# Logits ahead of the turn of the probabilities, and two convolution tiles between the first turns

## The diff under test

In the stream of TensorE, each head's logits (from head 2 on) stand ahead of the turn of the head two before it, and the tiles 2 and 3 of h stand behind the turns of heads 0 and 1. VectorE masks a head's logits before it copies the turned probabilities of the head two before it. ScalarE makes head 2's exponential behind head 0's copy, copies the last convolution products after head 3's exponential, and makes the convolution's high parts at head 5 (before: head 3); VectorE makes its low parts at head 5 (before: head 4). At head 6 ScalarE makes the high parts of two chunks of w_out. GpSimd makes the low part of chunk 6 of w_out ahead of the convolution.

```diff
--- before.py
+++ after.py
@@ -680,7 +680,7 @@
                     pe.matmul(D[i % 2][:, n], qi_lo[:, i, :], ki_hl[:, n], start=False, stop=True
                               ).then_inc(dots_ready, 1)
 
-            def conv_input(kind):
+            def conv_input(kind, tiles):
 
                 if kind == "c":
                     pe.wait_ge(conv_x_loaded, 16)
@@ -690,7 +690,7 @@
                     pe.wait_ge(proj_out, UNIT["v7"] + 1)
                 for i in range(4):
                     pe.wait_ge(w_loaded[RAW_SLOT[AT[kind, i]]], 16 * RAW_TURN[AT[kind, i]])
-                for c in range(CT):
+                for c in tiles:
                     for k in range(KT):
                         weight = raw_of(AT[kind, k // 2])[:, k % 2 * AW + c * P:k % 2 * AW + (c + 1) * P]
                         mm = pe.matmul(conv_tile(c + (CT if kind == "h" else 0)), weight, conv_x[:, k, :],
@@ -828,12 +828,14 @@
 
             logits(0)
             logits(1)
-            conv_input("c")
-            conv_input("h")
+            conv_input("c", range(CT))
+            conv_input("h", range(0, 2))
             for h in range(HEADS):
-                turn_probs(h)
                 if h + 2 < HEADS:
                     logits(h + 2)
+                turn_probs(h)
+                if h < 2:
+                    conv_input("h", range(h + 2, h + 3))
                 if h >= 2:
                     values(h // 2 - 1, h % 2)
                 if h == HEADS - 2:
@@ -1080,17 +1082,16 @@
             exponentials(0)
             exponentials(1)
             highs(AT["wo", 6] + 1)
-            conv_copy(2)
-            copy_probs(0)
-            highs(AT["wo", 7] + 1)
-            for h in range(1, HEADS):
+            for h in range(HEADS):
                 copy_probs(h)
-                if h + 1 < HEADS:
-                    exponentials(h + 1)
-                if h == 3:
+                if h + 2 < HEADS:
+                    exponentials(h + 2)
+                if h == 1:
+                    conv_copy(2)
+                if h == 5:
                     convolution_high()
-                elif h != 4:
-                    highs(AT["wo", 7] + h + 1 if h < 3 else AT["wo", 2] + h - 4)
+                elif h not in (0, 4):
+                    highs(AT["wo", 7] + h if h < 4 else AT["wo", 2] + h - 4)
             act.wait_ge(rinv_spread, 1)
             act.activation(rinv_turned[:], ps[:, 1, :].rearrange("p (c s) -> p c s", s=P), ACT.Copy).then_inc(rinv_copied, 1)
             highs(FIRST_GU + 2)
@@ -1195,7 +1196,7 @@
             pool.wait_ge(above_found, 1)
             pool.tensor_scalar(unselected[:], mask[:], -1.0, PENALTY, ALU.add, ALU.mult).then_inc(unselected_ready, 1)
 
-
+            lows(AT["wo", 6] + 1)
             pool.wait_ge(par_loaded, 32)
             tap = lambda t: chan[:, t * CT:(t + 1) * CT][:, :, None].to_broadcast([P, CT, P])
             u = gated[:, 0:CT, :]
@@ -1209,7 +1210,6 @@
             pool.tensor_tensor(conv[:], conv[:], gate_b[:], ALU.mult).then_inc(conv_done, 1)
             pool.wait_ge(conv_done, 1)
             pool.tensor_tensor(tapped[:], conv[:], conv[:], ALU.mult).then_inc(squared, 1)
-            lows(AT["wo", 6] + 1)
             pool.wait_ge(squared, 1)
             link(pool.tensor_tensor(tapped[:, 0:2, :], tapped[:, 0:2, :], tapped[:, 2:4, :], ALU.add))
             pool.tensor_tensor(tapped[:, 0, :], tapped[:, 0, :], tapped[:, 1, :], ALU.add).then_inc(conv_folded, 1)
@@ -1374,10 +1374,10 @@
                     dve.tensor_scalar(c_ms, ps[:, 1, 0:1], 1.0 / AW, EPS, ALU.mult, ALU.add).then_inc(conv_mul, 1)
                     dve.wait_ge(p_ready, HEADS)
                     dve.reciprocal(rinv, rsum).then_inc(rinv_ready, 1)
-                copy_probs(h)
                 if h + 2 < HEADS:
                     mask_logits(h + 2)
-                if h == 4:
+                copy_probs(h)
+                if h == 5:
                     for c in range(CT):
                         dve.wait_ge(conv_hi, c + 1)
                         dve.scalar_tensor_tensor(mix_lo[:, CT + c, :], conv[:, c, :], chan[:, 16 + c:17 + c],
```

## The program it belongs to

```python
u = gate_c * h                                  # gate_c, h, gate_b: columns of x @ w_in
conv_out = gate_b * causal_depthwise_conv3(u)   # 512 channels
# attention: 8 heads x 64; of 1024 keys the 256 with the highest index score are kept
logits = einsum(q, k_sel) * HEAD_DIM ** -0.5
p = softmax(where(valid, logits, -inf))
out = einsum(p, v_sel)
mixed = concatenate([rms_norm(out, g[:512]), rms_norm(conv_out, g[512:])])
x = layer_norm(alpha * x + mixed @ w_out)
gate, up = split(x @ w_gate_up)                 # 2816 each
x = layer_norm(alpha * x + (silu(gate) * up) @ w_down)
```

## Where the time went without the edit

| | |
|---|---|
| median of 3 runs | 301.1 us (298.62 to 314.69) |
| time of the profiled execution | 299.29 us |
| its span, slowest of 8 cores | 297.1 us (all cores: 294.6 to 297.1) |
| TensorE busy | 284.3 us, 96% |
| VectorE busy | 245.3 us, 83% |
| ScalarE busy | 173.0 us, 58% |
| GpSimd busy | 99.3 us, 33% |
| HBM read | 61.40 MB |
| chain of work that ended last | TensorE 81%, DMA 10%, VectorE 3% |

### Profiler output for the unedited kernel

How to read it: one execution, slowest core, us unless ns; L and a number is a source line. 1 busy time by engine, 2 the same in 40 slices (tenths; PEclk the granted TensorE clock), 3 DMA queues, 4 the chain that set the end, 5 groups by cost and what they waited for, 6 DMA issues and landing times.

```text
span 297.1 us, 4392 instructions; the slowest of 8 cores (294.6 to 297.1 us)
## 1 busy us (share of the span) xinstructions
PE 284.3 (96%) x1616; PEld 238.8 (80%) x1616; DVE 245.3 (83%) x372; ACT 173.0 (58%) x247; POOL 99.3 (33%) x88
## 2 busy tenths in 40 slices
PE   7899989999999999999998999999999999999991
PEld 7688976787887888888997788968888888888881
DVE  1657579799999999999947778799899888989936
ACT  3666475666555250624059879286777877777720
POOL 1026029995089964320109894600000000000000
PEclk9999999999999999999999999999999999999998
DMA  7999924203960223960069238999999999999902
GB/s 148 318 332 309 232 83 112 104 3 93 279 265 2 55 87 117 311 212 0 2 246 287 104 97 256 306 331 324 337 349 324 304 336 306 340 327 334 331 4 71
DMA packets 18757, 62.21 MB, mean 209 GB/s; under 512 B 2352, under 2 KB 2864, under 8 KB 18736
## 3 DMA queue, kind: packets, MB, share of 16 engines
q1 hardware_dynamic: 18736, 61.93, 65.5%
HBM read 61.40 MB, written 0.52 MB: 208 GB/s over the span
## 4 chain that ended last, share of the span: by engine, by line
PE 81%; DMA 10%; DVE 3%; issue 1%; POOL 1%; SPq 1%; ACT 1%; DVEq 0%; POOLq 0%; ACTq 0%
PE banks L642 26%; DMA raw<-wqi 8%; PE banks L905 7%; PE banks L909 7%; PE banks L906 7%; PE banks L593 5%; PE banks L696 5%; PE banks L595 5%; PE banks L594 5%; PE banks L791 3%; DMA raw<-opening 3%; PE banks L778 2%; PE banks L667 2%; PE banks L679 1%; PE banks L680 1%
## 5 line engine op out<-in xcount | busy, mean ns | idle before, releaser
L642 PE MATMUL banks<-w_hi,x_hi 128*128 128x512 f32 x144 | 57.5, 399 | 1.6 <-DVE x_lo L469 1.0
L642 PE MATMUL banks<-w_hi,x_lo 128*128 128x512 f32 x144 | 57.3, 398 | 0.0
L642 PE MATMUL banks<-w_lo,x_hi 128*128 128x512 f32 x144 | 56.7, 394 | 0.0
L451 ACT ACTIVATE w_hi<-raw 128x1024 fp32r<-128x1024 f32 (+1 forms) x52 | 52.7, 1052 | 5.1 <-DMA raw<-wqi 3.3
L461 DVE TENSOR_TENSOR w_lo<-raw,w_hi 128x1024 fp32r<-128x1024 f32 (+1 forms) x40 | 50.2, 1292 | 5.9 <-ACT w_hi L451 5.6
L1310 DVE TENSOR_SCALAR_CACHE_REDUCE mask<-scores,small 128x1024 bf16<-128x1024 f32 x31 | 39.6, 1278 | 1.0
L1169 POOL TENSOR_TENSOR small<-small 128x1 f32<-128x1 f32 x4 | 4.2, 1049 | 101.2 <-DVE small L1411 101.2
L905 PE MATMUL banks<-w_hi,x_hi 128*128 128x512 f32 x88 | 35.7, 406 | 0.5 <-DVE x_lo L1447 0.5
L461 POOL TENSOR_TENSOR w_lo<-raw,w_hi 128x1024 fp32r<-128x1024 f32 x12 | 29.3, 2462 | 16.3 <-ACT w_hi L451 15.3
L909 PE MATMUL banks<-w_hi,x_lo 128*128 128x512 f32 x88 | 34.8, 395 | 0.0
L906 PE MATMUL banks<-w_lo,x_hi 128*128 128x512 f32 x88 | 34.5, 392 | 0.0
(11 more groups left out here) (182 smaller groups left out, 576.1 us busy)
## 6 DMA issues: line engine op xcount, KB each, us to landing
raw<-wstream SPq DMA_DIRECT2D x58, 512.0 KB, 10.7
raw_b<-wstream SPq DMA_DIRECT2D x20, 512.0 KB, 13.0
raw_s<-wstream SPq DMA_DIRECT2D x16, 512.0 KB, 13.3
raw<-wqi SPq DMA_DIRECT2D x4, 520.0 KB, 20.0
raw<-opening SPq DMA_DIRECT2D x8, 256.0 KB, 7.1
raw_x<-xs SPq DMA_DIRECT2D x3, 512.0 KB, 15.1
raw_b<-opening SPq DMA_DIRECT2D x4, 256.0 KB, 8.6
raw_s<-xs SPq DMA_DIRECT2D x2, 512.0 KB, 12.3
```

The source lines that it names most:

```text
L451: act.activation(high, whole, ACT.Copy).then_inc(w_high, 1)
L642: mm = pe.matmul(dst, row, part, start=first, stop=last)
```

## A guess before measuring

TensorE was taken to set the pace where the change acts, with DMA full for nearly all the rest. -0.8 + 0.6 + 0.3 + 0.4 = +0.5 us on the profiled 299.29 us gave 299.8 us, range 298.0 to 302.6 us.

## Measured

Run time went up by 1.4%.

| | before | changed |
|---|---|---|
| median (6 runs each) | 299.21 us | 303.36 us |
| ratio, 95% interval | | 1.0136 [1.009, 1.0182] |
| profiled execution | 299.29 us | 302.97 us |
| its span, slowest core | 297.1 us | 300.9 us |

A forecast was written before the change was run, and what follows sets the result against it.

The forecast's parts named there:

- The hole of 0.80 us before head 2's turn would go: TensorE, first turns: its wait for the exponential before head 2's turn vanishes, 0.8 us off the path.
- The copies of the turned probabilities would collide with the later split: VectorE and ScalarE, heads 6 and 7: 0.4 to 0.8 us new wait at head 7's turn, 0.3 us at its copy.
- The block of loads would be about 3 us late: Loads at 177.95 us, behind GpSimd's three low parts that wait for the convolution's result: about 3 us later.
- 0.4 us of that lateness would not be covered: End of kernel: loads stop some 15 us before it, so most lateness is covered, 0.4 us added for the rest.
- Nothing would happen between the last turn and the feed-forward: Stage of the mix, after head 7's turn and copy: the prediction's sum has no term for it.
- The slow case that was named: Last blocks of the feed-forward: the 3 us of late loads reach them in full, 303 us, the strongest way to slower.

## Afterwards

### Why the prediction was wrong

The forecast was 299.8 us (298.0 to 302.6 us), a change too small to see; measured were 303.36 us, 1.4% slower.

**Main cause.** With two convolution tiles between the first turns, the convolution is made later, and it is split into high and low parts two heads later on ScalarE and one head later on VectorE. GpSimd makes its three low parts of w_out only behind that: from 173.83 us for 9.05 us, in place of from 170.48 us for 7.07 us. That hurts in two ways. First, GpSimd and VectorE now work side by side through the mix. An add of VectorE that takes 0.29 us took 2.50 us, because GpSimd had started its own operation 0.07 us earlier; TensorE waited 1.86 us for it and then ran, on four of the eight cores, 3.7 us at its lower clock (granted 0.54 on the slowest core), which cost 1.3 us more. Second, the loads whose buffers these low parts free are issued late, the block behind them by 4.7 us. On the slowest core of the profiled execution the first way is nearly everything: 3.2 of the 3.8 us between the two spans lie between the end of the selection and the end of the mix, and none behind it. That GpSimd's late low parts are the root is shown by two runs: with the tiles and the split moved but the old order of turns and logits the ratio was 1.0096 [1.0066, 1.0125], and with all of the change kept but two of the three low parts given to VectorE, and the one that collided with the add held back, it fell to 1.0034 [1.0011, 1.0058]. How much of their delay comes from the tiles and how much from the new place of the split was not measured: the convolution was made at 168.93 us, and ScalarE began its split 3.2 us later.

**The two ways do not add.** Holding GpSimd's low part back until VectorE's add was done took the stage up to the end of the mix from 45.3 to 46.7 us down to 44.0 us, but left the ratio at 1.0102 [1.0052, 1.0152]; the feed-forward behind it grew from 105 us to as much as 109.7 us, since ScalarE then waited for weights. The collision had covered the late loads. A block of loads made 5 us late in the kernel before, with nothing else changed, gave 1.0065 [1.0037, 1.0093].

Step by step:

- *The hole of 0.80 us before head 2's turn would go.* It did. The stretch from the selection to the mix became 0.5 us shorter (29.22 us in place of 29.71 us). The order of logits and turns alone, without the tiles moved, measured 1.0012 [0.9988, 1.0035].
- *The copies of the turned probabilities would collide with the later split and cost 0.9 us, 0.6 us of it ahead of head 7's turn and 0.3 us at its copy.* The 0.6 us did not come: head 7's turn started 0.8 us sooner behind the selection than before (24.16 us in place of 24.97 us). The 0.3 us did, between that turn and the mix.
- *The block of loads would be about 3 us late.* Right in kind, too small: it was 4.7 us, because GpSimd's three operations not only start 2.7 us later but take 2.0 us longer beside VectorE.
- *0.4 us of that lateness would not be covered.* This term was mis-sized. A block made 5 us late, alone in the kernel before, cost about 1.9 us. The term was taken from the 15 us between the last load and the end, but the last chunk isn't needed at the end: the high part of the hidden rows stands behind the last chunks' splits in ScalarE's stream, so with the colliding low part held back the waits showed at 282 to 286 us of a span of 300 us.
- *Nothing would happen between the last turn and the feed-forward.* This is the step that failed outright: the sum has no term for that stage, though it turned the 0.5 us gained up to there into a loss of 1.9 to 3.2 us (43.5 us from the end of the selection to the end of the mix before, 45.3 to 46.7 us after). The trace of the kernel before showed GpSimd's work at 170.48 to 177.55 us. Moved by 3 us and more it had to lie on VectorE's work for the mix, and the forecast held no case of two engines that slow each other.
- *The slow case that was named: 303 us, if 3 us of late loads reach the end in full.* It comes close in time by coincidence. Its mechanism is real, but in the changed kernel as it stands most cores, the slowest among them, lose their time before it: from the end of the mix to its own end a core takes 104.4 to 104.5 us on five of the eight, no more than before.

The Trainium skill's page "SBUF — State Buffer", section "Who interferes with whom", says that a VectorE instruction with two inputs in SBUF contends with a GpSimd instruction that reads SBUF, that the port pair they share is an exclusive lock, and that the order of issue decides who blocks. The traces agree: the add behind GpSimd's operation ended 0.15 us after it, and four such operations took 6.36 us beside three of GpSimd's in place of 1.23 us, in a run where GpSimd did not wait for the convolution's split. VectorE's copies out of the banks, which read one input from there, kept their 0.69 us beside GpSimd's convolution.

What stays open: how the 4.1 us are shared between the two ways on each core, since the single removals have overlapping intervals; why the clock fell on four cores and not on the others behind the same wait; and whether two low parts moved from GpSimd to VectorE would also make the kernel before faster, in which case the 1.0034 owes something to that.

### What to carry to other kernels

Ask of work that is moved what waits for its result on the other engines, and where that work will then lie: here two convolution tiles, the last of them ending 3.6 us later, and a later split pushed 7 us of GpSimd's work onto the stage in which VectorE sets the pace. Where VectorE reads two inputs from SBUF beside a GpSimd instruction that reads SBUF too, reckon with one waiting for the other (2.50 us in place of 0.29 us here), and keep their low-priority work apart by a wait. The wait on the split did that here: with GpSimd's later low part held back, taking this wait out as well moved the ratio from 1.0102 to 1.0222. Slack in a stream of loads is to be read at the instruction that stands behind the last load in the converting engine's stream, not at the end of the kernel; and when one of two delays is removed, look for the other before counting the gain.

### What was not expected of the hardware

- A VectorE add of 0.29 us took 2.50 us when it started 0.07 us behind a GpSimd operation of 2.42 us, and GpSimd's operations of 2.4 us stretch to 3 us (9.05 us for three) beside VectorE's of the same kind.
- A wait of TensorE of 1.85 to 1.92 us was followed by a granted clock of 0.54 to 0.61 over the next 3.7 us on four cores, and by no fall on the other four. With 14 transposes put in the wait the granted clock stayed at 1.00 and the stage from the selection to the end of the mix took 45.4 us on all eight, without the 1.3 us of the fall.
- Late loads showed on some cores only: with a block of loads 5 us late and nothing else changed, the feed-forward took 104.4 to 104.8 us on four cores and 105.3 to 106.1 us on the others.
